# Half of the refills of the expert weights issued from ScalarE's queue

## The chip, the cores and the metric

The kernel runs on one core of one Trainium2 chip. The metric is device time in microseconds, the median of several executions; the time of the kernel before is 1544.28 us, from three.

## The reference, cut to what matters

The reference runs two blocks on 256 tokens of width 1024, all in fp32. The first block has two layers (a gated linear recurrence with an FFN, then block attention with an FFN). The second has three branches side by side (a bidirectional RWKV-7 mixer, a multi-scale pool, grouped attention), an output projection, and at the end a layer of 16 experts that choose their tokens. The change touches only this last layer:

```
aff = softmax(h @ router)                      # h: normed tokens, 256 x 1024; 16 experts
vals, idx = top_k(aff per expert, 32)          # every expert takes its 32 best tokens
xg = h[idx]                                    # 32 x 1024 per expert
hid = silu(xg @ w_gate) * (xg @ w_up)          # w_gate, w_up: 1024 x 1024 per expert
y = (hid @ w_down) * vals                      # w_down: 1024 x 1024 per expert
x = x + scatter_add(idx, y);  out = rms_norm(x)
```

Each expert reads three matrices of 4 MB (a MB in this text is 1024 KB; the profile's MB are a million bytes, so 2 MB are 2.097 of them) and uses them for 32 tokens: the stage reads 192 MB of weights and multiplies them with few tokens.

## The kernel before, in words

The program is written engine by engine (TensorE, VectorE, ScalarE, GpSimd, and SyncE, short SP, which issues DMAs), with semaphores between the engines. All weights come from HBM in the order of their use, in chunks of 16 tiles of 128 x 128 (1 MB). Two chunks of experts' weights make a pair (2 MB). There are 96 pairs, six per expert: pairs 6x and 6x+1 are the gate matrix of expert x, 6x+2 and 6x+3 its up matrix, 6x+4 and 6x+5 its down matrix. On chip there are 11 places for pairs (`PAIRS`); pair g goes to place g % 11. A place consists of two slots, in the ring of the weights or in memory that earlier stages have left.

The first 11 pairs are loaded while the stages before still run: ScalarE issues pairs 0 to 5, 9 and 10 (pair 10 in two halves), SP pairs 6 to 8. All others, 11 to 95, are refills: pair g may be loaded once TensorE has read pair g - 11. SP issues them in the order of g in `sync_program`, one wait and one DMA for each. The wait is on the semaphore `freed`, which TensorE raises with a matmul that comes after the last one that reads the slot. Pair 95 goes in two halves (`in_one` is false for it), so that TensorE can begin with the first. SP has nothing else to do in this stage but to store the output at the end.

TensorE's row of work for expert x is: gate product (32 tokens as stationary operand, the weights moving), two transposes of the affinities, up product, transposes of the hidden values, down product, sixteen products that add the expert's result to the tokens by the selection in `comb`. For some experts the gathering of the next four experts' tokens follows. The first and the last expert do their products in quarters of the columns, the others in halves; the last one's down product is done column half by column half.

ScalarE's row of work for expert x is short: wait for the transposes (`g_flip`) and, from the second expert on, for the products of the expert before (`e_mix`), copy to `comb`; wait for the gate product (`e_gate`) and for the hidden values of the expert before (`e_hid`), Tanh of the gate; for some experts, copy gathered tokens (`gathered`). At expert 12 it also issues the load of the final gain (0.5 MB). VectorE multiplies Tanh, gate and up into the hidden values, first gate and Tanh, then, when the up product is there, up.

In a profile, L1713 is ScalarE's helper for all its operations, L699 and L706 TensorE's helpers for matmuls and transposes, L2184 a helper of VectorE. L3163 and L3167 are SP's issues of pairs and of the halves of pair 95, L2095 and L2100 ScalarE's issues of the first pairs and of the halves of pair 10.

Of the kernel before, what the change touches and what calls it, by code (L numbers as in the profile page):

```python
# [31 lines left out]
EXPERTS, CAP = 16, 32  # L32
# [141 lines left out]
def by_quarters(x):  # L174

    return x in (0, EXPERTS - 1)
# [41 lines left out]
FIRST_EXPERT = NCHUNKS - EXPERTS * 3 * KD * KD // TPC  # L218
# [8 lines left out]
PAIRS = ((7, 6), (9, 8), (11, 10), (13, 12), (17, 14), (16, 15), (2, 3), (4, 5), (0, 1), (19, 18), (20, 21))  # L227
AHEAD_PAIRS, BRANCH_PAIRS, RING_PAIRS = 4, 2, 3
W_OUT_PAIR, NORM_PAIR = AHEAD_PAIRS + BRANCH_PAIRS + RING_PAIRS, len(PAIRS) - 1
N_PAIRS = (NCHUNKS - FIRST_EXPERT) // 2  # L230

def in_one(g):

    return g not in (NORM_PAIR, N_PAIRS - 1)

def places():

    out, last, fills, ring = [], {}, collections.Counter(), collections.deque(range(SLOTS))  # L240
    for c in range(NCHUNKS):
        g, second = divmod(c - FIRST_EXPERT, 2)
        for start, stop, lent in LENT:
            if c == stop:
                ring = collections.deque(x for x in ring if x not in lent)
        for start, stop, lent in LENT:
            if c == start:
                ring.extendleft(reversed(lent))
        if c < FIRST_EXPERT:
            slot = ring[0]  # L250
            ring.rotate(-1)
        else:
            slot = PAIRS[g % len(PAIRS)][second]
        signal = PAIRS[g % len(PAIRS)][0] if c >= FIRST_EXPERT and in_one(g) else slot
        fills[signal] += signal == slot
        out.append((slot, fills[signal], last.get(slot), signal))
        last[slot] = c
    return out

PLACES = places()
# [1443 lines left out]
            ins.then_inc(s.x_sum, 1)  # L1705

def scalar_program(e, m, s, dram):
    B, hT, xT = m.B, m.hT, m.xT
    link = Links(e, s.a_link)  # L1710

    def act(out, in_, f, **kw):
        return e.activation(out, in_, f, **kw)  # L1713
# [59 lines left out]
    for hh in range(LRU_HEADS):  # L1773
        for n in range(2):
            c = 2 * hh + n
# [3 lines left out]
        for n in range(2):  # L1779
            c = 2 * hh + n  # L1780
# [156 lines left out]
    def prepare(ct, un):  # L1937
        if ct:
            e.wait_ge(s.prepared, 2 * ct)
        if ct >= 2:  # L1940
            e.wait_ge(s.rwkv_out, ct - 1)
        e.wait_ge(s.v_flip, ct + 1)
        act(un.vs, B[6][:, 0:T], ACT.Copy).then_inc(s.v_tok, 1)
        yield
        e.wait_ge(s.kk_max, ct + 1)
        act(m.sq, m.sq, ACT.Sqrt).then_inc(s.kk_root, 1)
        yield
        for d in range(2):
            yield
            e.wait_ge(s.lora, 2 * ct + d + 1)  # L1950
            if d:
                e.wait_ge(s.prepared, 2 * ct + 1)
            act(m.w_, B[6][:, 0:T], ACT.Tanh, scale=0.5, bias=m.half0[:, d * KR + ct:d * KR + ct + 1])
            act(m.a_, B[6][:, T:2 * T], ACT.Tanh, scale=0.5, bias=m.half0[:, (2 + d) * KR + ct:(2 + d) * KR + ct + 1]).then_inc(s.lora_tanh, 1)
            yield
            e.wait_ge(s.lora_tanh, 2 * ct + d + 1)
            act(m.a_, m.a_, ACT.Identity, scale=0.5, bias=m.col("one_half")).then_inc(s.a_sig, 1)
            act(m.wi, m.w_, ACT.Exp, scale=0.5 * math.exp(-0.5), bias=m.col("decay_bias", 0))
            act(m.w_, m.w_, ACT.Exp, scale=-0.5 * math.exp(-0.5), bias=m.col("decay_bias", 1)).then_inc(s.w_exp, 1)
            yield  # L1960
            yield
            yield
        yield
# [71 lines left out]
    first = prepare(0, m.units[0])  # L2035
# [92 lines left out]
    def gathered(g, half, bank):  # L2128
        e.wait_ge(s.x_sum, 2 * g + half + 1)
        act(m.xg[g % 2][:, half * 512:(half + 1) * 512], bank[:, :], ACT.Copy).then_inc(s.x_out, 1)  # L2130
# [2 lines left out]
        gathered(0, half, B[2 + half])  # L2133

    for x in range(EXPERTS):
        e.wait_ge(s.g_flip, x + 1)
        if x:
            e.wait_ge(s.e_mix, x)
        act(m.comb, B[2][:, 0:T], ACT.Copy).then_inc(s.comb, 1)  # L2140
        e.wait_ge(s.e_gate, x + 1)
        if x == EXPERTS - BATCH:
            e.dma_start(m.final_gain, dram["final_gain"]).then_inc(s.late, 16)
        if x:
            e.wait_ge(s.e_hid, x)
        if by_quarters(x):
            act(m.act_, B[0][:, 0:QW], ACT.Tanh, scale=0.5).then_inc(s.e_tanh, 1)
        else:
            act(m.half_e, B[0][0:HALF, 0:HW], ACT.Tanh, scale=0.5).then_inc(s.e_tanh, 1)
        if x % BATCH in (1, 2) and x // BATCH + 1 < BATCHES:  # L2150
            gathered(x // BATCH + 1, x % BATCH - 1, B[3])

# [987 lines left out]
def sync_program(e, m, s, dram, owners):  # L3140
    e.dma_start(m.pk[:, 0:EARLY_COLS], dram["packed"][:, 0:EARLY_COLS]).then_inc(s.consts, 16)
    e.dma_start(m.xin, dram["x"].rearrange("(m p) d -> p m d", p=P)).then_inc(s.x_in, 16)
    def freed(last):

        before = owners[:last + 1]
        if before[-1] == "tensor":
            e.wait_ge(s.freed, before.count("tensor"))
        else:
            e.wait_ge(s.freed_v, before.count("vector"))

    for c, (slot, _, last, _) in enumerate(PLACES[:FIRST_EXPERT]):
        if c == KEYS_CHUNK:
            e.wait_ge(s.xT, 8 * NORM_KV + SEVEN_COLS)
        if last is not None:
            freed(last)
        e.dma_start(m.slots[slot], dram["weights"][c]).then_inc(s.filled[slot], 16)
    for g in range(N_PAIRS):
        place, c = g % len(PAIRS), FIRST_EXPERT + 2 * g
        if g < len(PAIRS) and PAIRS[place][0] >= SLOTS:
            continue  # L3160
        freed(PLACES[c + 1][2])
        if in_one(g):
            e.dma_start(m.pairs[place], dram["experts"][g]).then_inc(s.filled[PAIRS[place][0]], 16)  # L3163
            continue
        for second in range(2):
            half = slice(second * TPC * P, (second + 1) * TPC * P)
            e.dma_start(m.pairs[place][:, half], dram["experts"][g][:, half]).then_inc(s.filled[PAIRS[place][second]], 16)  # L3167
    for j in range(NT):
        e.wait_ge(s.out_row[j], 1)
        e.dma_start(dram["out"][0, j * P:(j + 1) * P, :], m.yg[:, j * D:(j + 1) * D]).then_inc(s.stored, 16)  # L3170
    e.wait_ge(s.stored, 16 * NT)

def build(nc, dram):

    with contextlib.ExitStack() as ctx:
        m, s = Memory(nc, ctx), Signals(nc, ctx)
        block = ctx.enter_context(nc.Block())
        feed = Feed(None, m, s)

        @block.tensor
        def _(e):
            feed.pe = e
            tensor_program(e, m, s, feed)

        @block.vector
        def _(e):
            vector_program(e, m, s, feed.vectors, feed.sevens)

        @block.scalar  # L3190
        def _(e):
            scalar_program(e, m, s, dram)

        @block.gpsimd
        def _(e):
            pool_program(e, m, s)

        @block.sync
        def _(e):
            sync_program(e, m, s, dram, feed.owners)  # L3200
    order = sum(feed.chunks, [])
    assert len(order) == NTILES, (len(order), NTILES)
    return order
# [107 lines left out]
def pack_weights(x, order):  # L3311
    w = matrices(x)
    out = np.empty((FIRST_EXPERT, P, TPC, P), np.float32)
    pairs = np.empty((N_PAIRS, P, 2, TPC, P), np.float32)
    for i, (name, k, n) in enumerate(order):
# [3 lines left out]
        else:  # L3319
            pairs[(c - FIRST_EXPERT) // 2, :, (c - FIRST_EXPERT) % 2, at, :] = tile  # L3320
    return out.reshape(FIRST_EXPERT, P, TPC * P), pairs.reshape(N_PAIRS, P, 2 * TPC * P)

# [16 lines left out]
```

## Time and profile before

| what | value |
| --- | --- |
| median of 3 executions | 1544.28 us (1543.34 to 1544.87) |
| the profiled execution's own time | 1543.36 us |
| its span in the profile | 1541.6 us |
| mean granted clock of TensorE | 0.988 |
| TensorE busy with matmuls | 1482.0 us, 96% of the span |
| VectorE, ScalarE busy | 817.8 us, 293.6 us |
| read from HBM | 404.59 MB, 263 GB/s over the span |

The span is the time between the first and the last instruction of the profiled execution; 1.8 us of the execution's own time lie around it. Times inside a profile count from the start of the span. Busy time says that an engine had an instruction under way, not that it ran at its peak, and a mean over the span covers stages with different limits, of which the experts' stage, from about 1100 us on, is the last.

### The profile page before, as it was taken

What the parts mean: (1) busy time and instruction counts of PE and PEld (TensorE: products, weight loads), DVE (VectorE), ACT (ScalarE), POOL (GpSimd) and SP (SyncE); (2) the same over time, 40 slices, a digit from 0 to 9 for tenths busy, and PEclk for the clock granted to TensorE, in tenths of its full rate; (3) what the DMA queues carried; (4) which work ended last, traced back from release to release, by engine and by line L of the source; (5) the groups of instructions that cost most, each with busy time, mean ns of one, the idle gap of its engine ahead of it and who ended that gap; (6) DMA issues with size and microseconds to landing.
All of it is one profiled execution on the core that took longest, in us unless ns stands there. A gap on an engine that the chain in (4) does not pass through costs nothing.

```text
span 1541.6 us, 26421 instructions
## 1 busy us (share of the span) xinstructions
PE 1482.0 (96%) x11360; PEld 1099.1 (71%) x11360; DVE 817.8 (53%) x1751; ACT 293.6 (19%) x706; POOL 75.9 (5%) x97
## 2 busy tenths in 40 slices
PE   8999999999999999999999999999999999999996
PEld 7778999997889999988777778878633333333323
DVE  6896999896749987566745745343311101101102
ACT  2542100002322100013434433221100000000002
POOL 0240000000000000010111103000000000000000
PEclk9999999999999999999999999999999999999999
DMA  9985657769825745543111112339899999999997
GB/s 395 402 315 176 228 229 272 298 269 377 358 83 191 293 165 168 174 151 137 57 57 57 42 45 82 122 124 403 326 428 427 428 428 428 427 427 427 427 428 298
DMA packets 44532, 407.36 MB, mean 264 GB/s; under 512 B 4728, under 2 KB 7032, under 8 KB 7808
## 3 DMA queue, kind: packets, MB, share of 16 engines
q1 hardware_dynamic: 40448, 383.01, 62.5%
q10 hardware_dynamic: 3968, 22.66, 3.8%
q8 instruction: 90, 1.47, 0.4%
q14 instruction: 26, 0.21, 0.0%
HBM read 404.59 MB, written 1.06 MB: 263 GB/s over the span
## 4 chain that ended last, share of the span: by engine, by line
PE 84%; DVE 9%; DMA 3%; ACT 2%; issue 1%; POOL 1%; SPq 0%; POOLq 0%; DVEq 0%; ACTq 0%
PE bank L699 82%; DMA weight_ring<-experts 2%; DVE arena L2178 2%; ACT arena L1713 2%; PE bank L706 1%; DVE arena L2184 1%; DVE arena L2372 1%; DVE ies_modulation_rows_rstd L2184 1%; DVE ies_modulation_rows_rstd L3023 1%; POOL arena L3058 1%; DVE normed_T_residual_T L2184 0%; DMA arena<-weights 0%; DVE arena L2181 0%; DVE arena L2206 0%; DVE ies_modulation_rows_rstd L3016 0%
## 5 line engine op out<-in xcount | busy, mean ns | idle before, releaser
L699 PE MATMUL bank<-arena 64*64 64x64 f32 (+7 forms) x5990 | 571.3, 297 | 7.1 <-DVE arena L2178 3.2
L699 PEld LDWEIGHTS bank<-arena 64*64 64x64 f32 (+3 forms) x5990 | 412.6, 155 | 144.6 <-issue 109.8
L699 PE MATMUL bank<-normed_T_residual_T,weight_ring 128*128 128x256 f32 (+1 forms) x1680 | 353.1, 350 | 1.0 <-DVE arena L2178 0.5
L699 PEld LDWEIGHTS bank<-normed_T_residual_T,weight_ring 128*128 128x128 f32 x1680 | 280.1, 190 | 35.3 <-issue 3.3
L699 PE MATMUL bank<-arena,weight_ring 128*128 128x256 f32 (+2 forms) x1468 | 285.8, 336 | 1.7 <-DVE arena L2184 1.6
L1713 ACT ACTIVATE arena<-bank 128x256 f32<-128x256 f32 (+4 forms) x320 | 115.2, 367 | 865.9 <-PE bank L699 531.5
L699 PEld LDWEIGHTS bank<-arena,weight_ring 128*128 128x128 f32 x1468 | 240.2, 191 | 27.6 <-issue 4.9
L2184 DVE SCALAR_TENSOR_TENSOR ies_modulation_rows_rstd<-ies_modulation_rows_rstd,bank 64x512 f32<-64x512 f32 (+1 forms) x32 | 20.7, 647 | 267.4 <-ACT ies_modulation_rows_rstd L1713 186.5
L699 PE MATMUL bank<-normed_T_residual_T,arena 128*128 128x128 f32 (+2 forms) x626 | 128.6, 354 | 2.1 <-ACT normed_T_residual_T L1713 2.1
L2178 DVE TENSOR_TENSOR arena<-bank,arena 128x256 f32<-128x256 f32 (+2 forms) x225 | 89.1, 418 | 52.6 <-PE bank L699 39.5
L699 PEld LDWEIGHTS bank<-normed_T_residual_T,arena 128*128 128x128 f32 (+1 forms) x626 | 93.9, 184 | 21.0 <-issue 13.6
L2178 DVE TENSOR_TENSOR arena<-arena 128x128 f32<-128x128 f32 (+5 forms) x211 | 90.1, 442 | 10.5 <-ACT arena L1713 3.9
L1713 ACT ACTIVATE arena<-arena 128x256 f32<-128x256 f32 (+2 forms) x118 | 56.6, 512 | 153.8 <-DVE arena L2178 114.6
L3058 POOL TENSOR_TENSOR arena<-arena 128x256 f32<-128x256 f32 (+5 forms) x71 | 64.2, 912 | 272.0 <-DVE arena L2178 134.4
L699 PE MATMUL bank<-arena,ies_modulation_rows_rstd 128*32 128x512 f32 (+1 forms) x380 | 71.5, 558 | 5.2 <-DVE ies_modulation_rows_rstd L3016 5.2
L699 PE MATMUL bank<-weight_ring,arena 128*32 128x512 f32 (+1 forms) x304 | 74.3, 594 | 0.0
L2178 DVE TENSOR_TENSOR arena<-weight_ring 128x1024 f32<-128x1024 f32 (+1 forms) x50 | 59.5, 1190 | 19.6 <-PE bank L699 19.0
L2178 DVE TENSOR_TENSOR arena<-weight_ring,arena 128x512 f32<-128x512 f32 (+1 forms) x100 | 67.7, 677 | 3.4
L2206 DVE SCALAR_TENSOR_TENSOR weight_ring<-weight_ring,arena 128x1024 f32<-128x1024 f32 x54 | 64.5, 1234 | 4.0 <-DMA weight_ring<-weights 3.7
L2184 DVE SCALAR_TENSOR_TENSOR arena<-arena 128x128 f32<-128x128 f32 (+2 forms) x136 | 63.5, 506 | 4.1 <-PE bank L699 1.4
L3023 DVE COPY ies_modulation_rows_rstd<-bank 64x512 f32<-64x512 f32 x14 | 9.7, 694 | 100.3 <-PE bank L699 100.3
L699 PE MATMUL bank<-ies_modulation_rows_rstd,arena 32*128 32x256 f32 (+1 forms) x272 | 46.4, 387 | 12.6 <-DVE ies_modulation_rows_rstd L3023 11.2
(164 smaller groups left out, 768.6 us busy)
## 6 DMA issues: line engine op xcount, KB each, us to landing
weight_ring<-weights SPq DMA_DIRECT2D x146, 1024.0 KB, 5.2
arena<-experts SPq DMA_DIRECT2D x55, 2048.0 KB, 27.7
weight_ring<-experts SPq DMA_DIRECT2D x25, 2048.0 KB, 27.8
arena<-weights SPq DMA_DIRECT2D x41, 1024.0 KB, 10.3
arena<-experts ACTq DMA_DIRECT2D x7, 2048.0 KB, 18.8
normed_T_residual_T<-experts SPq DMA_DIRECT2D x7, 2048.0 KB, 27.5
arena<-packed ACTq DMA_DIRECT2D x1, 2785.5 KB
arena<-bias_by_distance ACTq DMA_DIRECT2D x2, 1024.0 KB, 10.5
```

The source lines that it names most:

```text
L699: return e.matmul(out, lhsT, rhs, start=start, stop=stop, skip_group_check=True)
L706: return e.transpose(out, in_, ident[0:n, 0:n])
L1713: return e.activation(out, in_, f, **kw)
L2178: return e.tensor_tensor(out, a, b, op)
L2184: return e.scalar_tensor_tensor(out=out, in0=a, scalar=sc, in1=b, op0=op0, op1=op1)
L2206: ins = e.scalar_tensor_tensor(out=w, in0=w, scalar=1.0, in1=m.silu_row, op0=ALU.mult, op1=ALU.mult, accum_out=m.mod[:, at:at + 1])
L2372: e.reciprocal(m.rg[:, o], m.rg[:, o]).then_inc(s.gate_sig, 1)
L3023: e.tensor_copy(m.ye_w, B[3][HALF:P, 0:HW]).then_inc(s.e_y, 1)
L3058: return e.tensor_tensor(out, a, b, op)
```

## The change

ScalarE issues the refills with odd numbers from 11 to 93, SP the even ones and pair 95 (`by_scalar`). ScalarE has no free-running loop for them: they stand at two places in its row of work. After the Tanh of expert x it issues the refill of the place that one of the two gate pairs of expert x has left; after the copy to `comb` of expert x+1 it issues those of the up pairs and down pairs of expert x. Of the pairs left by expert x, 6x, 6x+2 and 6x+4 are refilled by ScalarE (with pairs 6x+11, 6x+13 and 6x+15), and 6x+1, 6x+3 and 6x+5 by SP. The wait on the freed slot is the same on either engine (`slots_freed`, until now a function inside `sync_program`). The semaphores that tell of a landing, the places and TensorE's work are as before.

```diff
+PAIRS_EACH = N_PAIRS // EXPERTS
+def by_scalar(g):
+
+    return g >= len(PAIRS) and in_one(g) and g % 2 == 1
+
+def slots_freed(e, s, owners, last):
+
+    before = owners[:last + 1]
+    if before[-1] == "tensor":
+        e.wait_ge(s.freed, before.count("tensor"))
+    else:
+        e.wait_ge(s.freed_v, before.count("vector"))
...
-def scalar_program(e, m, s, dram):
+def scalar_program(e, m, s, dram, owners):
...
+    def load_again(x, first, stop):
+
+        for before in range(PAIRS_EACH * x + first, PAIRS_EACH * x + stop):
+            g = before + len(PAIRS)
+            if g < N_PAIRS and by_scalar(g):
+                slots_freed(e, s, owners, PLACES[FIRST_EXPERT + 2 * g + 1][2])
+                e.dma_start(m.pairs[g % len(PAIRS)], dram["experts"][g]).then_inc(s.filled[PAIRS[g % len(PAIRS)][0]], 16)
+
     for x in range(EXPERTS):
         e.wait_ge(s.g_flip, x + 1)
         if x:
             e.wait_ge(s.e_mix, x)
         act(m.comb, B[2][:, 0:T], ACT.Copy).then_inc(s.comb, 1)
+        if x:
+            load_again(x - 1, PAIRS_EACH // 3, PAIRS_EACH)
         e.wait_ge(s.e_gate, x + 1)
...
             act(m.half_e, B[0][0:HALF, 0:HW], ACT.Tanh, scale=0.5).then_inc(s.e_tanh, 1)
+        load_again(x, 0, PAIRS_EACH // 3)
...
 def sync_program(e, m, s, dram, owners):
...
-    def freed(last):
...
     for g in range(N_PAIRS):
         place, c = g % len(PAIRS), FIRST_EXPERT + 2 * g
         if g < len(PAIRS) and PAIRS[place][0] >= SLOTS:
             continue
-        freed(PLACES[c + 1][2])
+        if by_scalar(g):
+            continue
+        slots_freed(e, s, owners, PLACES[c + 1][2])
         if in_one(g):
             e.dma_start(m.pairs[place], dram["experts"][g]).then_inc(s.filled[PAIRS[place][0]], 16)
             continue
```

## Rows read from the trace of the kernel before

**Rows 1.** The page: chain by engine; GB/s in 40 slices of the span.

```profile
PE 84%; DVE 9%; DMA 3%; ACT 2%; issue 1%; POOL 1%; SPq 0%; POOLq 0%; DVEq 0%; ACTq 0%
...
GB/s 395 402 315 176 228 229 272 298 269 377 358 83 191 293 165 168 174 151 137 57 57 57 42 45 82 122 124 403 326 428 427 428 428 428 427 427 427 427 428 298
```

**Rows 2.** Windows: length, busy PE, PEld, DVE, ACT, POOL, clock, DMA share, GB/s.

```profile
1074.00:1083.00 9.00, 9.00 (x48) 8.07 (x48) 3.47 (x9) 1.25 (x3) 0.00 (x0) 1.00 1.00 426
1120.00:1160.00 40.00, 37.12 (x184) 12.80 (x180) 4.83 (x10) 2.31 (x5) 0.00 (x0) 1.00 1.01 428
...
1480.00:1520.00 40.00, 37.10 (x214) 13.70 (x214) 4.37 (x9) 0.86 (x2) 0.00 (x0) 1.00 1.01 428
```

**Rows 3.** DMA queues and issues, 1120 to 1520 us (q1 is SP's, q10 ScalarE's).

```profile
q1 hardware_dynamic: 11679, 170.14, 100.1%
...
arena<-experts SPq DMA_DIRECT2D x49, 2048.0 KB, 28.2
```

**Rows 4.** The chain that ended last, in order of time: start, length, what.

```profile
1495.01 0.33 SPq L3167
...
1495.38 35.72 DMA weight_ring<-experts
...
1531.15 1.12 PE bank L699 x32
```

**Rows 5.** TensorE in order of time: the last expert's up product.

```profile
1521.40 3.66 PE L699 MATMUL bank<-arena 128*32 128x256 f32 x64
```

**Rows 6.** SP's issues in order of time, those to one memory merged.

```profile
1101.73 0.33 SPq L3163 DMA_DIRECT2D weight_ring<-experts  x1
...
1464.65 19.94 SPq L3163 DMA_DIRECT2D arena<-experts  x6
```

**Rows 7.** Line L3163, its one issue between 1484.2 and 1484.5 us.

```profile
DMA to landing us min/median/max: 36.2/36.2/36.2
```

**Rows 8.** Waits of SP, 1097 to 1531 us: total, times, longest.

```profile
SPq L3163 <- PE bank L699: 391.3, 85, 30.4
```

**Rows 9.** Tile experts, from 1040 us: issues by ScalarE, ns min/median/max.

```profile
L2095 ACTq DMA_DIRECT2D arena<-experts x7: 335/455/945, 1043.5 to 1086.2; - x7
```

**Rows 10.** ScalarE in order of time: `comb` and Tanh of experts 1, 14, 15.

```profile
1122.97 0.38 ACT L1713 ACTIVATE arena<-bank 128x256 f32<-128x256 f32 x1 [17.17 <-PE bank L706]
1123.25 0.58 ACT L1713 ACTIVATE ies_modulation_rows_rstd<-bank 64x512 f32<-64x512 f32 x1
...
1497.97 0.38 ACT L1713 ACTIVATE arena<-bank 128x256 f32<-128x256 f32 x1 [26.07 <-PE bank L706]
...
1521.50 0.38 ACT L1713 ACTIVATE arena<-bank 128x256 f32<-128x256 f32 x1 [22.68 <-PE bank L706]
```

**Rows 11.** VectorE in order of time: hidden values of expert 14, idle time before.

```profile
1504.97 0.68 DVE L2184 SCALAR_TENSOR_TENSOR ies_modulation_rows_rstd<-ies_modulation_rows_rstd,bank 64x512 f32<-64x512 f32 x1 [5.43 <-PE bank L699]
```

**Rows 12.** DMA queues where both were busy: 1060 to 1068, 1074 to 1083.

```profile
q1 hardware_dynamic: 109, 1.79, 52.1%
q10 hardware_dynamic: 113, 1.62, 47.9%
...
q1 hardware_dynamic: 127, 2.08, 54.1%
q10 hardware_dynamic: 123, 1.75, 45.9%
```

**Rows 13.** To landing: L2100 at 1096.1 (1 MB); L3163 at 1055.8 (2 MB).

```profile
DMA to landing us min/median/max: 5.4/5.4/5.4
...
DMA to landing us min/median/max: 15.2/15.2/15.2
```

**Rows 14.** Windows around a drop of the granted clock, columns as in rows 2.

```profile
1198.90:1201.60 2.70, 2.64 (x16) 2.31 (x16) 0.60 (x3) 0.00 (x0) 0.00 (x0) 1.00 1.00 425
1201.70:1205.00 3.30, 3.30 (x10) 0.74 (x10) 0.00 (x0) 0.00 (x0) 0.00 (x0) 0.50 1.00 427
1205.10:1210.50 5.40, 5.40 (x27) 1.26 (x23) 0.00 (x0) 0.00 (x0) 0.00 (x0) 1.00 1.02 434
```

More of the change, by code:

```diff
@@ L3142, in sync_program @@
     e.dma_start(m.xin, dram["x"].rearrange("(m p) d -> p m d", p=P)).then_inc(s.x_in, 16)
-    def freed(last):
[L3145 to L3149, printed above, removed]
     for c, (slot, _, last, _) in enumerate(PLACES[:FIRST_EXPERT]):
@@ L3154, in sync_program @@
         if last is not None:
-            freed(last)
+            slots_freed(e, s, owners, last)
         e.dma_start(m.slots[slot], dram["weights"][c]).then_inc(s.filled[slot], 16)
@@ L3191, in _ @@
         def _(e):
-            scalar_program(e, m, s, dram)
+            scalar_program(e, m, s, dram, feed.owners)
         @block.gpsimd
```

## The prediction

> **What bounds the kernel now.** I read the page's chain summary and its row of GB/s [rows 1], then the stretches of the experts' stage [rows 2, 3], then the end of the chain [rows 4], and last what each refill is issued after and how long it takes to land [rows 6, 7]. The summary puts 84% of the span down to PE and 3% to DMA. Taken alone that says that TensorE sets the time and that transfers hardly matter. The GB/s row says otherwise: from about 1110 us to the end of the experts the sixteen DMA engines move 427 to 428 GB/s in nearly every slice, and the windows show their busy share at 1.00 to 1.01 [rows 2]. Hardly any time is left in which more could be moved. The end of the chain shows what that means: the last half pair is issued at 1495.38 and lands 35.72 us later, at 1531.1, and PE starts on it at 1531.15 [rows 4]. So the end is set twice, nearly to the microsecond: by a stream of transfers without a gap, and by a TensorE that reaches the last pairs just after they have landed.
>
> How close the two run is seen at pair 93 (the second half of the last expert's up matrix). The row of six issues that begins at 1464.65 and lasts 19.94 us holds pairs 88 to 93, so 93 is issued at 1484.3 [rows 6]; it takes 36.2 us to land [rows 7], so it is there at 1520.5. PE begins that matrix at 1521.40 and works on it for 3.66 us, so it comes to the second half 1.83 us later, at 1523.2 [rows 5]. The margin is 2.7 us. A refill near the end that lands more than 3 us later than now is paid in full by the end.
>
> **The change, part by part.** Of the 85 refills (pairs 11 to 95) SP keeps the 42 even ones and the two halves of 95; ScalarE gets the 42 odd ones from 11 to 93. No byte is added or removed.
>
> *Issue cost.* SP is not short of issue time: it waits 391.3 us of this stage for slots [rows 8]. Taking issues off it gives nothing. On ScalarE an issue of a pair took 335 to 945 ns [rows 9]. Two of them stand between the copy to `comb` and the Tanh of each expert, 0.7 to 1.9 us; Tanh now starts 0.28 us after the copy does [rows 10]. VectorE uses the Tanh at once, but then stands idle for 5.43 us until the up product is there [rows 11]. The delay fits in that idle time, cost 0. If that cover were gone it would be 0.7 to 1.9 us for each of 14 experts, 9 to 27 us. Of the added waits on freed slots none can hold ScalarE up: a refill of gate slots stands behind the end of that gate product, and those of up and down slots behind the next expert's gate product, when PE has long gone past them.
>
> *When a refill is issued.* This is the part that costs. SP issues when the slot is freed. ScalarE issues at its place in its row of work: the refills for the first half of expert x's up and down matrices only after the copy to `comb` of expert x+1, behind the gate product of x+1. The copy for expert 1 begins at 1122.97 and that for expert 14 at 1497.97 [rows 10]. Pairs 91 and 93 therefore go out at about 1498.5 to 1499, where 93 left at 1484.3: 14 us later. The odd refills are now issued three at a time, once per expert.
>
> *How two queues share.* Before, one first-in-first-out queue serves the pairs in the order of use. Where both queues were busy before, at the start of the stage, the total stayed 426 GB/s against 427 to 428 with one [rows 2], and ScalarE's queue got 1.62 of 3.41 MB and 1.75 of 3.83 MB [rows 12]: 48% and 46%, so about half. The Trainium skill, DMA: Bandwidth & Descriptors, section Rules for kernel authors, has the rule that speaks against the change: issuing from several engines brings no bandwidth, as all run on the same 16 DMA engines and interleave, and it only saves issue time. The trace agrees (426 against 428 GB/s); by that rule alone, with the issue time worth nothing, the kernel would stay at 1544.3 us, which is the first rival below.
>
> *The sum.* SP's queue moves 170.14 MB in the 400 us from 1120 to 1520 [rows 3], 425.4 GB/s, so a 2 MB pair (2.097 MB) takes 4.93 us. From an issue to the landing there is an overhead on top: 5.4 us for 1 MB alone, less 2.46 us of moving it, gives 2.9 us; 15.2 us for 2 MB at half rate, less 9.86 us, gives 5.3 us [rows 13]. Pair 13 leaves ScalarE behind the `comb` of expert 1, at 1123.4, so ScalarE's data flows from about 1126.3 on. From there it has 41 pairs to move (13 to 93). At half rate each takes 9.86 us, three take 29.6 us; the expert's period is (1521.50 - 1122.97) / 14 = 28.5 us [rows 10]. ScalarE's queue gets a new three slightly before it has finished the old, so it never runs empty and falls behind by about 1 us per expert. SP at 1126.3 has 40.6 pairs left (pair 8, issued at 1101.73 [rows 6], begins to move at 1104.6, and in the 21.7 us from there the stream moves 4.4 pairs: 8, 12, 11, 14 and part of 16). Both together: 81.6 x 4.93 = 402.1 us, so the last bytes land between 1528.4 (overhead 2.9) and 1530.8 (5.3), and ScalarE's last pair, 93, is among them because the queues get half each of nearly equal loads. I take 1529.8 for pair 93, nearer the middle than either end, as a row speaks for both. PE wanted it at 1523.2: 6.6 us late. From there the rest follows as before (the second half of up, Tanh's product, the flips, both halves of down, the norm), except for the 0.4 us in which PE waited for the last half pair, which has now landed before. 6.6 - 0.4 = 6.2 us. Bounds: with 4.91 us a pair (427 GB/s) and no late start, 81.6 x 4.91 ends at 1526.9, 3.3 us more on the span; with the stream's present end of 1531.1, 7.5 us more.
>
> *The clock.* PE would stand for some 5 us before pair 93. In this trace the granted clock is 0.50 from 1201.7 to 1205.0 (the lower level, 1.2 GHz) and 1.00 after; just before it fell PE did sixteen thin matmuls, the products with `comb` [rows 14]. A drop of 3.3 us costs half of that, 1.6 us. Whether this wait brings one is not shown, for no such wait stands in this stage; I bound it by 0 and 3.2 (two drops) and take 0.8, half of one drop. 6.2 + 0.8 = 7.0 us.
>
> The profiled execution took 1543.36 us with a span of 1541.6; it would take 1550.4, its span 1548.6. The runs' median lies 0.9 us over it, so I predict 1544.28 + 7.0 = 1551.3 us.
>
> **The rivals.** (1) *Not slower.* ScalarE's queue gets a little more than half, or finds SP's queue empty often enough, and pair 93 lands in time. It decides from 9.67 us a pair on ((1522.7 - 1126.3) / 41), which is 51% of the stream. Then the end is again that of the whole stream, 1544.3 us; at 50.5% about 2 us more. For it: the need is only 1 point over half, and SP has times without a waiting refill. Against it: both shares seen were under half [rows 12]. This is also the case in which the change does nothing that can be measured. (2) *Under half, earlier waits.* At 46% a pair takes 10.7 us on ScalarE's queue, three take 32 us against a period of 28.5. PE then waits already for pairs of experts 13 and 14, the slots are freed later, and SP has nothing to issue while ScalarE's pairs are late. PE's waits of up to some 3 us each come to some 9 us by the end: 1553.3 us, with a clock drop on top about 1555. (3) *A gap at the start.* Pair 11 leaves ScalarE after the first Tanh, some 2.5 us later than now. SP's pair 12 fills the stream meanwhile; if it does not, the stream shifts by at most 2.5 us and all later landings with it: 1553.8 us.
>
> **How the numbers follow.** Forecast (pair 93 and its neighbours late, 3.3 to 9 us): 0.62. Rival 2: 0.15. Rival 3: 0.05. Rival 1: 0.15. Faster, which needs a stream that moves more with two queues than with one, for which no row speaks: 0.03. A measurement here tells 0.2%, 3.1 us, from no change. Slower: 0.82, same 0.15, faster 0.03. The range goes from 1546 (rival 1 at 50.5%, 2 us, below the least of the forecast's bounds, 1547.6) to 1556 (the bound of 7.5 with two drops of 1.6, or rival 2 with one).
>
> **What would show it.** After the change the experts' stage should still stand at 426 to 428 GB/s, with q10 holding about 45% of its bytes. ScalarE's refills should land about 13 us after their issue for the first of a group and 30 for the third, and later by about 1 us per expert; SP's should land sooner than the 28 us that they take now [rows 3]. The chain should end over a transfer issued by ScalarE, and the waits list PE behind a DMA from ScalarE's line with 5 to 8 us, nearly all of it after 1495. Tanh to product on VectorE should keep an idle time over 3 us. I am wrong if the stage's GB/s falls or rises by over 2, if PE waits for no odd pair, or if the waits come from the first experts.

## The result and the profile after

The kernel after took 1551.44 us in the median of 20 runs (1550.21 to 1558.71); the kernel before, in the same comparison, 1545.76 us (1543.22 to 1557.79, 20 runs). The ratio, estimated from all these runs and not from the two medians, is 1.0034, interval 1.0021 to 1.0048, which is 5.3 us more (3.2 to 7.4). The two medians are 5.7 us apart, the two shortest times 7.0. The profiled execution took 1550.43 us with a span of 1548.6, against 1543.36 and 1541.6 before: 7.0 us more.

First the page of the kernel after: the chain by engine, and the row of GB/s, as [rows 1].

```profile
PE 82%; DVE 9%; DMA 4%; ACT 3%; issue 1%; POOL 1%; ACTq 0%; SPq 0%; DVEq 0%; POOLq 0%
...
GB/s 395 398 319 170 228 238 274 296 254 394 338 83 200 289 177 172 164 138 137 70 41 56 56 30 107 111 137 427 328 427 428 427 427 427 428 427 427 427 428 221
```

The stream stands at 427 to 428 GB/s in the same slices as before. The queues of that stage, 1120 to 1520 us, as [rows 3] (q1 is SP's, q10 ScalarE's):

```profile
q1 hardware_dynamic: 6008, 86.37, 50.8%
q10 hardware_dynamic: 5885, 84.25, 49.6%
...
arena<-experts ACTq DMA_DIRECT2D x26, 2048.0 KB, 25.1
arena<-experts SPq DMA_DIRECT2D x25, 2048.0 KB, 21.1
```

86.37 + 84.25 = 170.62 MB against 170.14 before: nothing more and nothing less was moved in those 400 us. Half of it now comes over ScalarE's queue. So the loss is not one of bandwidth; it is in what arrived when. The waits from 1097 us to the end show where (total, times, longest):

```profile
PEld bank L714 <- DMA weight_ring<-experts: 7.7, 1, 7.7
PE bank L714 <- DMA weight_ring<-experts: 6.8, 1, 6.8
PEld bank L714 <- DMA arena<-experts: 2.6, 4, 1.4
```

One wait carries nearly all of it (L714 is the helper that was L699 before; PE and its weight load PEld stand before the same product). TensorE in order of time shows which: the second half of expert 13's down product, the first matmuls on pair 83, between the first half of the same product and the last expert's up product, which answers to [rows 5].

```profile
1478.92 3.63 PE L714 MATMUL bank<-arena,ies_modulation_rows_rstd 128*32 128x512 f32 x16 [0.52 <-DVE ies_modulation_rows_rstd L3042]
...
1489.30 5.00 PE L714 MATMUL bank<-weight_ring,ies_modulation_rows_rstd 128*32 128x512 f32 x16 [6.75 <-DMA weight_ring<-experts]
...
1528.98 3.66 PE L714 MATMUL bank<-arena 128*32 128x256 f32 x64
```

The last expert's up product begins at 1528.98 instead of 1521.40, 7.6 us later; the end is 7.0 us later. The chain that ended last (start, length, what) holds the transfer itself, issued by ScalarE:

```profile
1442.31 46.95 DMA weight_ring<-experts
1489.30 5.03 PE bank L714 x16
```

And ScalarE around that issue, in order of time, shows what else it issued there:

```profile
1440.94 0.82 ACTq L2157 DMA_DIRECT2D arena<-experts  x2
1441.80 0.44 ACTq L2168 DMA_DIRECT2D arena<-final_gain  x1
1442.29 0.59 ACT L1728 ACTIVATE ies_modulation_rows_rstd<-bank 64x512 f32<-64x512 f32 x1 [0.97 <-PE bank L714]
1442.31 0.42 ACTq L2157 DMA_DIRECT2D weight_ring<-experts  x1
```

Between pairs 79 and 81 (the two of 1440.94) and pair 83 (1442.31) stands a load that is no refill: the final gain table, 0.5 MB, 128 rows of 4 KB, which ScalarE has always loaded there, before the change too. From issue to landing pairs 79 and 81 took:

```profile
DMA to landing us min/median/max: 22.5/27.3/32.0
```

Pair 79 lands at 1463.5, pair 81 at 1473.3, 9.80 us later, and this 9.80 us is the rhythm of ScalarE's queue all through the stage. Pair 83 lands at 1489.26, 15.98 us after pair 81. So the gain table cost ScalarE's queue 6.18 us, while its 0.5 MB at half the stream's rate would be 2.46 us. The queues between 1469.5 and 1478, when the table passed, show why (packets, MB, share):

```profile
q1 hardware_dynamic: 181, 2.69, 74.5%
q10 hardware_dynamic: 177, 0.92, 26.2%
```

The Trainium skill, DMA: Bandwidth & Descriptors, section Queues, rings and completion order, says that an engine goes round its queues packet by packet, and that a packet typically holds 9 to 17 descriptors. The trace agrees with the going round, but not with that size: a turn here is a single row.

The wait cost more than its length. Windows around it (length, busy PE, PEld, DVE, ACT, POOL, granted clock, DMA share, GB/s):

```profile
1470.00:1482.50 12.50, 11.20 (x54) 2.94 (x52) 1.78 (x3) 0.97 (x2) 0.00 (x0) 1.00 1.01 426
1482.60:1485.20 2.60, 0.00 (x0) 0.00 (x0) 0.00 (x0) 0.00 (x0) 0.00 (x0) 1.00 1.03 429
1485.30:1489.20 3.90, 0.00 (x0) 0.00 (x0) 0.00 (x0) 0.00 (x0) 0.00 (x0) 0.50 1.02 433
1489.30:1492.00 2.70, 2.70 (x8) 0.69 (x10) 0.00 (x0) 0.00 (x0) 0.00 (x0) 0.50 1.04 443
1492.20:1494.30 2.10, 2.10 (x10) 0.34 (x6) 0.00 (x0) 0.00 (x0) 0.00 (x0) 1.00 0.95 406
```

While TensorE stood, the granted clock fell to 0.50 (1.2 GHz) and was still there when it went on, until 1492.1; the sixteen matmuls took 5.00 us instead of 3.63, so 1.4 us on top of the 6.75. The stops of 6.93 and 10.88 us before the same pair, in two experiments below, show the same: the granted clock fell to 0.50 while TensorE stood and was there when it went on.

### The profile page after: what moved, and what is told of

Its sections match the earlier page's. It is cut to its first block, busy times and chain, and to the rows that moved or that the text cites. A ratio compares the mean times of both kernels' runs of the same rounds, so it can differ in the third digit from the quotient of the medians.

```text
span 1548.6 us, 26421 instructions
## 1 busy us (share of the span) xinstructions
PE 1482.2 (96%) x11360; PEld 1099.0 (71%) x11360; DVE 818.0 (53%) x1751; ACT 295.1 (19%) x706; POOL 76.0 (5%) x97
## 4 chain that ended last, share of the span: by engine, by line
PE 82%; DVE 9%; DMA 4%; ACT 3%; issue 1%; POOL 1%; ACTq 0%; SPq 0%; DVEq 0%; POOLq 0%
PE bank L714 81%; DMA weight_ring<-experts 3%; DVE arena L2204 2%; ACT arena L1728 2%; PE bank L721 1%; DVE arena L2210 1%; DVE arena L2398 1%; DVE ies_modulation_rows_rstd L3049 1%; DVE ies_modulation_rows_rstd L2210 1%; POOL arena L3084 1%; DVE arena L2207 1%; DVE normed_T_residual_T L2210 0%; DMA arena<-weights 0%; DVE arena L2232 0%; DVE ies_modulation_rows_rstd L3042 0%
## 5 line engine op out<-in xcount | busy, mean ns | idle before, releaser
L714 PE MATMUL bank<-arena 64*64 64x64 f32 (+7 forms) x5990 | 572.2, 297 | 7.1 <-DVE arena L2204 3.0
L714 PEld LDWEIGHTS bank<-arena 64*64 64x64 f32 (+3 forms) x5990 | 412.8, 155 | 144.9 <-issue 109.0
L714 PE MATMUL bank<-normed_T_residual_T,weight_ring 128*128 128x256 f32 (+1 forms) x1680 | 353.2, 350 | 1.0 <-DVE arena L2204 0.5
L714 PEld LDWEIGHTS bank<-normed_T_residual_T,weight_ring 128*128 128x128 f32 x1680 | 280.1, 190 | 35.4 <-issue 3.3
L714 PE MATMUL bank<-arena,weight_ring 128*128 128x256 f32 (+2 forms) x1468 | 285.8, 336 | 1.7 <-DVE arena L2210 1.6
L714 PEld LDWEIGHTS bank<-arena,weight_ring 128*128 128x128 f32 x1468 | 240.2, 191 | 27.6 <-issue 4.9
L714 PE MATMUL bank<-normed_T_residual_T,arena 128*128 128x128 f32 (+2 forms) x626 | 127.2, 349 | 2.0 <-ACT normed_T_residual_T L1728 2.0
L714 PEld LDWEIGHTS bank<-normed_T_residual_T,arena 128*128 128x128 f32 (+1 forms) x626 | 93.6, 183 | 19.7 <-issue 11.6
L714 PE MATMUL bank<-arena,ies_modulation_rows_rstd 128*32 128x512 f32 (+1 forms) x380 | 71.6, 558 | 5.6 <-DVE ies_modulation_rows_rstd L3042 5.2
L714 PE MATMUL bank<-weight_ring,arena 128*32 128x512 f32 (+1 forms) x304 | 74.3, 594 | 0.0
L714 PE MATMUL bank<-ies_modulation_rows_rstd,arena 32*128 32x256 f32 (+1 forms) x272 | 45.5, 382 | 12.7 <-DVE ies_modulation_rows_rstd L3049 11.2
```

Of the source, the lines that this page charges most:

```text
L714: return e.matmul(out, lhsT, rhs, start=start, stop=stop, skip_group_check=True)
```

## The experiments

Two causes were now open for one loss. **G**: the gain table takes turns on ScalarE's queue and makes pair 83 late. **E**: the refills at the end, pairs 91 and 93 above all, leave ScalarE too late; that was the prediction's cause. In the kernel after, pairs 91 and 93 go out at 1505.5 and 1505.9, and land after

```profile
DMA to landing us min/median/max: 19.0/21.7/24.5
```

so pair 93 is there at 1530.3. TensorE, by then over 7 us late, comes to it at 1530.8 and doesn't have to wait. But before, it wanted pair 93 at 1523.2, as the prediction read it: without the earlier wait it would have waited here, 7 us at this landing and some 5 at the landing that the first experiment shows. The two causes lie over one another in this profile, and one profile can't part them. All diffs are against the kernel after, every kernel computes all of the reference, and microseconds in brackets are (ratio - 1) x 1545.8. Each ratio is against runs of the kernel before that were taken beside it.

**The gain table over SP's queue,** issued by SP ahead of pair 88.

```
-        if x == EXPERTS - BATCH:
-            e.dma_start(m.final_gain, dram["final_gain"]).then_inc(s.late, 16)
...
+GAIN_BEFORE = 88
...
+        if g == GAIN_BEFORE:
+            e.wait_ge(s.e_gate, EXPERTS - BATCH + 1)
+            e.dma_start(m.final_gain, dram["final_gain"]).then_inc(s.late, 16)
```

> The load of the final gain (0.5 MB) moved from ScalarE's queue to SP's, before pair 88. Theory G (the gain table is moved in 128 packets of 4 KB, and each takes a turn in the alternation of the two queues as a packet of 16 KB does; so it holds ScalarE's queue up by about 6 us, and pair 83 behind it comes 6.8 us late): the wait for pair 83 and the clock drop after it are gone; what stays is the late end of ScalarE's queue, a wait of 3 to 5 us before pair 93, and the kernel is 3 to 6 us over the kernel before. Theory E (the prediction's: only the end of the two equally loaded queues counts, pair 93 decides, the gain table is its 0.5 MB and no more): no change against the changed kernel, 6 to 7 us over the kernel before.

Measured: ratio 1.0027, 1.0009 to 1.0044 (+4.2 us), span 1546.1. The wait for pair 83 is gone; of TensorE's waits for experts' transfers this is left:

```profile
PEld bank L715 <- DMA arena<-experts: 1.0, 2, 0.5
```

Pair 83 lands at 1481.24. The jump is now on SP's queue (15.96 us between two of its pairs, 1477.38 to 1493.34), where no one waits for it; while the table's small rows pass there, ScalarE's queue is the faster one (7.20 us from pair 81 to 83), and behind it its pairs are 9.6 to 9.8 us apart again, up to pair 91. Pairs 91 and 93, issued at 1501.2 and 1501.6, took

```profile
DMA to landing us min/median/max: 19.0/22.8/26.6
```

so 93 landed at 1528.15. What follows pair 93 took 18.0 us before (1541.6 - 1523.2 - 0.4); 1528.15 + 18.0 = 1546.1, the span. But the expected wait of 3 to 5 us before pair 93 does not stand in this profile. The granted clock was 0.50 from 1489.4 to 1496.2 and from 1520.1 to 1523.5, and TensorE came to the last up product 4.9 us later than in [rows 5]:

```profile
1526.27 3.87 PE L715 MATMUL bank<-arena 128*32 128x256 f32 x64
```

It took 0.21 us more than the 3.66 of before, so hardly any of it was waiting: the landing and TensorE's own lateness coincide in this execution. That the late landing costs time is seen in the runs. In none of twelve was the time under 1546.79 us, while 17 of the 26 runs of the kernel before that were taken beside them were. G alone is thus not the whole.

**Only the last refills back on SP.**

```
-    return g >= len(PAIRS) and in_one(g) and g % 2 == 1
+    return len(PAIRS) <= g < 85 and g % 2 == 1
```

> The last odd refills, 85 to 93, issued by SP when their slots are freed; ScalarE keeps 11 to 83, and the gain table. Theory E: pair 93 leaves early again and lands in time, 0 to 1 us over the kernel before. Theory G: the wait for pair 83 stays as it is (about 6.8 us, and the clock drop), 6 to 8 us over the kernel before.

Measured: ratio 1.0044, 1.0027 to 1.006 (+6.8 us), span 1549.4. The gap on ScalarE's queue is there again (15.94 us), and TensorE, in order of time, shows the same wait at the same place:

```profile
1489.48 5.67 PE L714 MATMUL bank<-weight_ring,ies_modulation_rows_rstd 128*32 128x512 f32 x16 [6.93 <-DMA weight_ring<-experts]
```

That the late end alone makes the loss is refuted: it is gone here, and the loss is not.

**Both: the gain table on SP, and pairs from 85 on with SP.** The two diffs above together.

> The gain table on SP's queue and the last odd refills (85 to 93) on SP. Theory G: neither pair 83 nor pair 93 is late, the time of the kernel before within 1 us. Theory E: the same, since pair 93 is in time. If some 3 us or more stay, there is a third cause: the sharing of the two queues or ScalarE's issues themselves.

Measured: ratio 0.9988, 0.9968 to 1.0007 (-1.9 us, zero within the interval), span 1542.2. The chain ends as in [rows 4], over the last half pair:

```profile
1495.89 35.81 DMA weight_ring<-experts
```

Pairs 83 and 93 land at 1483.65 and 1521.09, and the wait for pair 83 is 0.55 us. So the two causes together are the whole loss, though 37 of 42 odd refills (pairs 11 to 83) still go over ScalarE's queue.

**The gain table loaded a second time on ScalarE's queue,** into memory that nobody reads then.

```
-LATE = {"consts": 32, "bias_out": 48, "passing": 64, "final_gain": 80}
+LATE = {"consts": 32, "bias_out": 48, "passing": 64, "final_gain": 96}
...
+            e.dma_start(m.sel, dram["final_gain"]).then_inc(s.late, 16)
```

> The gain table loaded twice on ScalarE's queue, the second time into memory that nobody reads any more. Theory G: another 5 to 6 us for everything behind it on that queue: PE waits 11 to 13 us for pair 83 and the kernel is 12 to 14 us over the kernel before. Theory E: 0.5 MB more in the stream, 1.2 us: 8 to 9 us over the kernel before.

Measured: ratio 1.0081, 1.0058 to 1.0104 (+12.5 us), span 1553.0. The time went up as expected, by some 7 us more than after; the place in the profile is a miss. Pair 83 landed 18.64 us after pair 81, not 22, because SP's queue ran empty meanwhile and ScalarE's had the stream to itself; and TensorE, which in this execution came to it 8.7 us later than in the kernel after (from 1097 us until it came there the clock was at the lower level for 41.0 us, against 23.9), waited 2.3 us for it, not 11 to 13. One profile of this kernel doesn't show the doubled wait; the next experiment does it with less in its way.

**The gain table in two halves of its columns:** the same bytes, 256 rows of 2 KB instead of 128 of 4 KB.

```
-            e.dma_start(m.final_gain, dram["final_gain"]).then_inc(s.late, 16)
+            e.dma_start(m.final_gain[:, 0:D // 2], dram["final_gain"][:, 0:D // 2]).then_inc(s.late, 16)
+            e.dma_start(m.final_gain[:, D // 2:D], dram["final_gain"][:, D // 2:D]).then_inc(s.late, 16)
```

> The gain table loaded on ScalarE's queue in two halves of its columns: the same 0.5 MB, in 256 packets of 2 KB where there were 128 of 4 KB. Theory G (a packet takes a turn, whatever its size): pair 83 lands 18 us or more after the ScalarE pair before it, where it was 16.0 with one table and is 9.8 without; less than the full 22 if SP's queue runs empty meanwhile; the wait for pair 83 grows by 2 to 5 us, and the kernel is 9 to 13 us over the kernel before. Rival B (bytes count, or the rows of HBM that the table is read from): 16 us between the two landings and 6 to 7 us over the kernel before, as with the changed kernel.

Measured: ratio 1.0065, 1.0033 to 1.0097 (+10.1 us), span 1558.0. Pair 83 landed 20.96 us after pair 81, so the table cost 11.16 us, with not a byte more than in the kernel after. By turns: 256 x (2,048 + 16,384) bytes = 4.72 MB, at 427 GB/s 11.05 us. The queues between 1475 and 1485 (packets, MB, share), and TensorE at pair 83:

```profile
q1 hardware_dynamic: 212, 3.10, 73.3%
q10 hardware_dynamic: 221, 1.13, 27.6%
```

```profile
1494.29 6.21 PE L714 MATMUL bank<-weight_ring,ies_modulation_rows_rstd 128*32 128x512 f32 x16 [10.88 <-DMA weight_ring<-experts]
```

Bytes as the price of the table are refuted by the landings (the interval of the time, 5.1 to 15.0 us, would not do it alone); turns hold within 0.11 us in both sizes.

**ScalarE's refills issued in time.** All odd refills of expert x behind its own Tanh; none wait for the `comb` of expert x+1. The gain table stays on ScalarE.

```
-        if x:
-            load_again(x - 1, PAIRS_EACH // 3, PAIRS_EACH)
...
-        load_again(x, 0, PAIRS_EACH // 3)
+        load_again(x, 0, PAIRS_EACH)
```

> ScalarE issues all three of its refills of an expert behind the Tanh of that expert, waiting there for each slot, so that an odd pair leaves when its slot is freed, as in the kernel before; two queues, the gain table on ScalarE's. Theory G+E (two causes of one kind, things queued too late or too big on a queue that only gets half): the late issue is gone, so pair 83 is in time, but the gain table still holds the queue up by 6 us, and pair 93 lands some 3 us late: 3 to 6 us over the kernel before. Theory L (only the late issue counts): 0 to 1 us over the kernel before. Theory S (sharing two queues costs by itself): over 5 us.

Measured: ratio 1.0022, 1.0004 to 1.0041 (+3.4 us), span 1547.6. Pair 83 now lands at 1481.02, soon enough, though the gap before it is again 15.94 us. Pair 93 goes out at 1485.9, close to the 1484.3 of the kernel before, yet takes

```profile
DMA to landing us min/median/max: 41.7/41.7/41.7
```

and lands at 1527.6, 4.4 us after 1523.2. Issued in time, ScalarE's row of pairs still stays 6 us behind after the table. In this execution drops of the clock made TensorE late, and no wait of over 0.15 us for a transfer stands in it; that 93's landing sets the end is argued from the sum, not seen in a wait. The sum gives a span of 1527.6 + 18.0 = 1545.6 us; the shortest of the twelve runs had 1545.9 (1547.66 us of time), and no run came near the 1543.2 of before.

**Issued in time, and the gain table on SP.** The diff just above and the first one.

> As the run with the prompt issues, and the gain table on SP's queue. Theory G+E and theory L: neither is late, 0 to 1 us over the kernel before, with 41 odd pairs still on ScalarE's queue at half the rate. Theory S: 3 us or more over it.

Measured: ratio 0.999, 0.9968 to 1.0013. The queues from 1120 to 1500 us:

```profile
q1 hardware_dynamic: 5615, 80.27, 49.7%
...
arena<-experts ACTq DMA_DIRECT2D x24, 2048.0 KB, 32.3
arena<-experts SPq DMA_DIRECT2D x25, 2048.0 KB, 27.8
```

Every odd refill is issued by ScalarE and half of the bytes go over its queue, as in the kernel after, and no loss can be measured. Pair 93 lands at 1520.08, where it landed at 1527.6 with the table in its queue. The profiled execution was one of the longer ones (1549.6 us; the twelve runs go from 1543.38 to 1552.88), with no wait for a transfer and 41.0 us at the lower clock between 1097 and 1535 us, against 27.3 in the profile of before; its span of 1547.8 tells of the clock, not of the queues.

**Only one refill in six over ScalarE** (one per expert, gate slots only), with the gain table on ScalarE.

```
-    return g >= len(PAIRS) and in_one(g) and g % 2 == 1
+    return g >= len(PAIRS) and in_one(g) and g % PAIRS_EACH == 5
```

> ScalarE keeps one refill in six, that of the first gate pair, behind the Tanh; SP issues the other five; the gain table stays on ScalarE's queue. Theory G+E: a queue with one pair per 28 us that gets half the stream lands it in 13 us, nothing queues up behind anything, and the time is that of the kernel before, 0 to 1 us over it. Theory S: 1 to 3 us over it, a sixth to a third of the loss.

Measured: ratio 0.9989, 0.9968 to 1.0011, span 1542.4. Landing times from 1120 to 1500 us:

```profile
arena<-experts ACTq DMA_DIRECT2D x8, 2048.0 KB, 15.1
arena<-experts SPq DMA_DIRECT2D x41, 2048.0 KB, 33.5
```

ScalarE's few pairs land 15.1 us after issue (13 expected): its queue is empty before each. Only pair 83 stands right behind the gain table. It takes 20.98 us, 5.9 more than the others, close to the 6.18 of before; but it is there at 1462.22, over 17 us before TensorE comes to it.

Six cases side by side, with all odd refills on ScalarE's queue unless told otherwise:

| | gain table on ScalarE | gain table on SP |
|---|---|---|
| refills behind the next `comb` | 1.0034 [1.0021, 1.0048] | 1.0027 [1.0009, 1.0044] |
| the same, from pair 85 on by SP | 1.0044 [1.0027, 1.006] | 0.9988 [0.9968, 1.0007] |
| issued in time | 1.0022 [1.0004, 1.0041] | 0.999 [0.9968, 1.0013] |

And where the two pairs landed in each profile, with the shortest time of all runs. In the profile of before TensorE comes to pair 83 at 1483.2 and to pair 93 at 1523.2.

| kernel | pair 83 lands | pair 93 lands | shortest time, us |
|---|---|---|---|
| before | 1471.5 | 1520.5 | 1543.2 |
| after | 1489.3 | 1530.3 | 1550.2 |
| gain table on SP | 1481.2 | 1528.2 | 1546.8 |
| from pair 85 on by SP | 1489.4 | 1520.1 | 1550.0 |
| both of these | 1483.7 | 1521.1 | 1543.1 |
| issued in time | 1481.0 | 1527.6 | 1547.7 |
| issued in time, gain table on SP | 1474.5 | 1520.1 | 1543.4 |
| one refill in six over ScalarE | 1462.2 | 1520.4 | 1543.3 |

Of the six cases only the two that take away both causes are back at the kernel before, and in the table just above the shortest time is that of before wherever both pairs land in time, or at most 0.5 us late, and nowhere else. Each cause alone makes a loss (4.2 us without the table, 6.8 without the late end) whose interval holds that of both together (5.3): TensorE, once 7 us late from the first, finds the second transfer landed. No kernel is measurably faster than the one before: the stream is full [rows 2], and its end and TensorE's coincide [rows 4].

## Why the prediction was right, and where it was not

**The size was right, in good part by luck.** 1551.3 us forecast, 1551.4 measured; for the profiled execution 1550.4 and 1548.6 of span, measured 1550.43 and 1548.6. But the forecast added 7.0 us to a kernel before of 1544.28 us, while the difference measured is 5.3 us on 1545.76. And most of the time in the profile was lost at another place than the one that was priced, as shown below.

**The stage's rate and the halves: right.** 427 to 428 GB/s in the slices; q10 has 49.6% of the time of the engines' packets (about 45% of bytes was forecast; 84.25 of 170.62 MB is 49%). A pair takes 9.80 us on ScalarE's queue (9.86 forecast). Half was thus exact, as the sum took it, and rival 2's 46% did not come.

**Landings: right.** The first of ScalarE's group of three behind the `comb` of expert 1 landed after 14.9 us (13 forecast) and the third after 33.4 (30); SP's in 21.1, sooner than the 28.2 of [rows 3].

**The issue cost: right.** Issues on ScalarE took 0.33 to 0.45 us each where they were looked at, and VectorE's idle time before the hidden values, 5.43 us in [rows 11], is still over 3:

```profile
1447.93 0.68 DVE L2210 SCALAR_TENSOR_TENSOR ies_modulation_rows_rstd<-ies_modulation_rows_rstd,bank 64x512 f32<-64x512 f32 x1 [4.34 <-PE bank L714]
```

The kernel issued in time with the gain table on SP keeps all these issues and costs nothing.

**Pair 93: the landing was nearly right, its path was not, and its price alone was too high.** 1529.8 forecast, 1530.3 measured, although it was issued at 1505.9, 7 us later than the 1499 of the sum. That didn't matter, since the sum took the end of both queues together (81.6 pairs at 4.93 us), and pair 93 is among the last to land whichever pairs before it were delayed. With the gain table moved to SP the forecast step stands alone: 93 lands at 1528.15, 1.7 us before the forecast, which makes 1528.15 - 1523.2 - 0.4 = 4.6 us of loss where 6.2 were priced; measured are 4.2, and 3.6 between the shortest times.

**The step that failed is the one that counts ScalarE's queue: "From there it has 41 pairs to move (13 to 93)."** There was a forty-second entry, the gain table of 0.5 MB, which ScalarE's row of work issues at expert 12. It was left out, and with it 6.18 us. The prediction followed the queue to pair 93 alone, though its own figures make pair 83 as tight: it is the thirty-sixth of the 41, so 1126.3 + 36 x 9.86 = 1481.3, and the kernel before reaches it 1.9 us later:

```profile
1483.21 3.60 PE L699 MATMUL bank<-weight_ring,ies_modulation_rows_rstd 128*32 128x512 f32 x16
```

So the wait came at 1482.55 before pair 83 of expert 13, and not, as forecast, "nearly all of it after 1495". Rival 2 named waits for pairs of expert 13, but by a queue with less than half of the stream, which was not so. By the prediction's own test (PE behind a DMA of ScalarE's line with 5 to 8 us) the wait is there with 6.8 us; in time it is a miss.

**The clock: right that a wait may bring a drop, sized low.** 0.8 us was taken as half of one drop; at this wait it was 1.4 us. 6.75 + 1.4 = 8.1 us, against 7.6 us by which the last expert's up product begins later; the 0.5 us between are there because TensorE came to pair 83 sooner than before, at 1482.55 against 1483.21. From there to the end 0.6 us comes back, of which 0.4 is the wait for the last half pair [rows 4].

**The rivals.** Rival 1 asked for over 51% of the stream on ScalarE's queue; it had 50.8% on SP's instead, and the kernel is slower by more than 0.2%. By the prediction's own working a share of 50.5% would cost 1126.3 + 41 x 9.76 - 1523.2 - 0.4 = 2.9 us, not the 2 from which the lower end of the range comes; and 81.6 x 4.93 is 402.3, not 402.1. Neither bears on the outcome. Rival 3, a gap at the start, is refuted by the GB/s row: the slice before the full stream has 328 against 326 before, and the next is 427.

What stays open: how large each cause is where both act can be given only by the sums above, since drops of the granted clock come at different places in every execution and fill or open the small margins before pairs 83 and 93. They also blur the loss itself. The kernel before took 1543.4 us at a mean granted clock of 0.990 and 1550.7 at 0.983; the kernel after took 1550.6 at 0.991 and 1551.4 at 0.983. It fits that the wait for pair 83 takes up what drops before it have cost, so that the loss is 7.0 us between the shortest times and less over all runs; but four of the twenty runs of the kernel after took 1555.2 to 1558.7 us, and no experiment was made to show it.

## What to carry to other kernels

Splitting a full stream over two queues cost nothing that could be measured here, but each queue keeps its own order at half the rate: what is issued late, or stands behind something else on its queue, lands late while the other queue's pairs land early, and an order that was right for one queue must be made anew for two. Before moving transfers to another engine's queue, list everything that queue already carries and count it in turns, not in bytes: a small load of narrow rows between wide ones takes a turn for each row. And when two delays lie one behind the other on one engine, taking either away alone leaves much or all of the loss; take away both before calling either harmless.

## What the runs showed of the hardware

- Two queues that were both full took turns row by row, with rows of 16 KB on one and of 16, 4 or 2 KB on the other: 181 and 177 packets with 2.69 and 0.92 MB in the same 8.5 us. 0.5 MB in 4 KB rows held its queue up for 6.18 us, in 2 KB rows for 11.16 us, beside 16 KB rows on the other.
- During a stop of TensorE of 6.75 us the granted clock fell to 0.50, from 1485.3 to 1492.1; the sixteen matmuls after the stop took 1.4 us more for it. The clock fell in the two other profiles with such a stop as well (6.93 and 10.88 us); most drops, as those of the gain table's run at 1489.4 and 1520.1, came without any stop for a transfer.
- The kernel before itself goes from 1543.2 to over 1554 us from run to run, and the mean granted clock goes with it: 0.987 to 0.990 in runs of 1543.2 to 1544.9 us, 0.981 in runs of 1553.7 to 1554.7 us in the experiments' comparisons. A profile of one execution shows one sample of that, which is why spans of single profiles above (1547.8 beside a ratio of 0.999) can't stand for a kernel.
